# mLSTM input and keys transposed by VectorE in 32x32 blocks and exchanged through memory

### What is the reference?

```python
xm_c = silu(conv4(xm)).reshape(B, S, H_ML, DH_IN)      # DH_IN = 256
xv = xm.reshape(B, S, H_ML, DH_IN)                     # the raw input, without the convolution
q = einsum('bshc,hck->bshk', xm_c, wq) * DK ** -0.5    # DK = 128
k = einsum('bshc,hck->bshk', xm_c, wk)
v = einsum('bshc,hcv->bshv', xv, wv)                   # DV = 256
# chunkwise matrix memory; over a chunk it comes to
s = einsum('bthk,bshk->btsh', q, k) * w_intra
C_new = decay * C + einsum('bsh,bshv,bshk->bhvk', wk, v, k)
n_new = decay * n + einsum('bsh,bshk->bhk', wk, k)
h = (s @ v + w_inter * (q @ C)) / max(|s.sum() + w_inter * (q @ n)|, exp(-m))
```

### What was edited?

Raw input: VectorE turns the six tiles of each part in 32x32 blocks as soon as it reaches them, GpSimd stores the turned blocks to memory and reads them back with the block rows and columns exchanged, and ScalarE and VectorE then make the high and the low part from what was read, out of SBUF instead of PSUM. Keys of heads 1 to 6: VectorE turns the k product in PSUM in 32x32 blocks, and they go through memory in the same way; heads 0 and 7 keep TensorE's transposes. In the turned heads ScalarE copies only the own keys out of PSUM. The k product runs over the first half of the columns with all its terms, then over the second, and only the second waits until the values have left bank 3. The low part of the state's sum has 256 columns instead of 258. A mask's memset goes from GpSimd to VectorE, and buffers are laid out anew.

```diff
--- before.py
+++ after.py
+        with ExitStack() as st2:
+            x_moved = sb_in(st2, "x_moved", [P, QUADS, STATE_KC, 2, QUAD])
+        xt_lo = sb_in(st, "xt_lo", [P, QUADS, STATE_KC, 2, QUAD], F32R)
...
+    turned_d = nc.dram_tensor("x_turned_rows", (P, QUADS * STATE_KC * 2 * QUAD), F32, kind="Internal").ap()
+    exchanged = turned_d.rearrange("(i k) (j w) -> j k i w", k=QUAD, j=QUADS)
+    k_turned_d = nc.dram_tensor("k_turned_rows", (P, COLS), F32, kind="Internal").ap()
+    k_exchanged = k_turned_d.rearrange("(i k) (j w) -> j k i w", k=QUAD, j=QUADS)
+    k_turned, k_moved = k_quads[:, 0], k_quads[:, 1]
...
+        def exchange_keys(h):
+
+            pool.wait_ge(k_turn_ok, TURNED.index(h) + 1)
+            pool.dma_start(k_turned_d, k_turned.rearrange("p j c f -> p (j c f)")).then_inc(k_move_ok, 16)
+            pool.wait_ge(k_move_ok, 16 * MOVES * TURNED.index(h) + 16)
+            for j in range(QUADS):
+                quadrant = k_moved[j * QUAD:(j + 1) * QUAD].rearrange("p i c f -> p i (c f)")
+                pool.dma_start(quadrant, k_exchanged[j]).then_inc(k_move_ok, 16)
+
         pool.wait_ge(rows_st, 16)
         pool.wait_ge(used, used_by("pair", KB - 1))
         for h in range(2):
             head_rows(h)
+        def exchange_quadrants(h):
+
+            pool.wait_ge(x_turn_ok, 2 * h + 2)
+            pool.dma_start(turned_d, x_turned[:].rearrange("p j c b f -> p (j c b f)")).then_inc(x_move_ok, 16)
+            pool.wait_ge(x_move_ok, 16 * MOVES * h + 16)
+            for j in range(QUADS):
+                quadrant = x_moved[j * QUAD:(j + 1) * QUAD].rearrange("p i c b f -> p i (c b f)")
+                pool.dma_start(quadrant, exchanged[j]).then_inc(x_move_ok, 16)
+
+        exchange_quadrants(0)
...
+            if h in TURNED:
+                exchange_keys(h)
             pool.wait_ge(cend_ok, h + 1)
             pool.dma_start(c_d[h], cend[:]).then_inc(c_st, 16)
+            if h + 1 < HEADS:
+                exchange_quadrants(h + 1)
             if h + 2 < HEADS:
                 pool.wait_ge(rec_ok, 4 * h + 3)
                 head_rows(h + 2)
...
-            for c in range(STATE_KC):
-                if h and c % 2 == 0:
-
-                    pe.wait_ge(*((cend_ok, h), (cst_ok, 2 * h), (gt_out, h))[c // 2])
-                    if h <= A_HEADS and c in (2, 4):
-                        pe.wait_ge(branch_a, 2 * h - 2 + c // 2)
-                for b in range(2):
-                    at = c % 2 * DV + b * P
-                    mm = nc.tensor.transpose(ps[:, 4 + c // 2, at:at + P], xm_raw[:, b, TAIL + c * P:TAIL + (c + 1) * P],
-                                             small[:, S_ID:S_ID + P])
-                if c in (3, STATE_KC - 1):
-                    mm.then_inc(v_mm, 1)
 
             ready(name)
             pe.wait_ge(z_out, h + 1)
-            pe.wait_ge(v_out, 3 * h + 1)
-            long_product(2, [(w_parts(name, b * P), C[b]) for b in range(2)],
-                         lambda b: pe.wait_ge(xclo_ok, 2 * h + b + 1)).then_inc(k_mm, 1)
-
-            pe.wait_ge(xt_lo_ok, 2 * h + 1)
+            for half in range(2):
+                if half:
+                    pe.wait_ge(v_out, h + 1)
+                cols = slice(half * HALF, (half + 1) * HALF)
+                for b in range(2):
+                    pe.wait_ge(xclo_ok, 2 * h + b + 1)
+                    for t, (wp, xp) in enumerate(terms(w_parts(name, b * P), C[b])):
+                        mm = nc.tensor.matmul(ps[:, 2 + half, :], wp, xp[:, cols], start=(b == 0 and t == 0),
+                                              stop=(b == 1 and t == 2))
+            mm.then_inc(k_mm, 1)
+
+            if h:
+                pe.wait_ge(cend_ok, h)
             for b in range(2):
                 for t, (wp, xp) in enumerate(terms(w_parts(name, (2 + b) * P), C[b])):
                     mm = nc.tensor.matmul(ps[:, 4, 0:Q_COLS], wp, xp[:, COLS - Q_COLS:], start=(b == 0 and t == 0),
@@ -785,13 +819,13 @@
                 branch_b(TAIL0)
 
             pe.wait_ge(k_out, 2 * h + 1)
-            for c in range(KEYS):
-                mm = nc.tensor.transpose(long_b[:, c * P:(c + 1) * P], kf[:, c * P:(c + 1) * P], small[:, S_ID:S_ID + P])
-            mm.then_inc(kt_mm, 1)
-
+            if h not in TURNED:
+                for c in range(KEYS):
+                    nc.tensor.transpose(long_b[:, c * P:(c + 1) * P], kf_all[:, c * P:(c + 1) * P], small[:, S_ID:S_ID + P])
             pe.wait_ge(q_out, h + 1)
+            kf_own = kf[:] if h in TURNED else kf_all[:, OWN_K0 * P:]
             for c in range(OWN_KC):
-                mm = nc.tensor.matmul(ps[:, 4, Q_COLS + c * OWN:Q_COLS + (1 + c) * OWN], kf[:, (OWN_K0 + c) * P:(OWN_K0 + c + 1) * P],
+                mm = nc.tensor.matmul(ps[:, 4, Q_COLS + c * OWN:Q_COLS + (1 + c) * OWN], kf_own[:, c * P:(c + 1) * P],
                                       qs[:], start=True, stop=True)
             mm.then_inc(s_mm, 1)
...
                 pe.wait_ge(kt_out, 3 * h + 3)
-                pe.wait_ge(xt_lo_ok, 2 * h + 2)
-                pe.wait_ge(v_one, 4)
+                pe.wait_ge(xt_lo_ok, XT_STEPS * (h + 1))
+                if h:
+                    pe.wait_ge(cst_ok, 2 * h)
+                    if h <= A_HEADS:
+                        pe.wait_ge(branch_a, 2 * h)
                 for c in range(STATE_KC):
-                    k, x = (k_pre[:, c, :], kp_lo[:, c, :]), (xt[:, c, :], xt_lo[:, c, :])
-                    for t, (kp, xp) in enumerate(terms(k, x)):
-                        mm = nc.tensor.matmul(ps[:, 5, 0:XW], kp, xp, start=(c == 0 and t == 0),
-                                              stop=(c == STATE_KC - 1 and t == 2))
+                    low = xt_lo[:, :, c, :, :].rearrange("p i b f -> p b i f")
+                    for t, (kp, xp) in enumerate(((k_pre, xt[:, c, :]), (k_pre, low), (kp_lo, xt[:, c, :]))):
+                        mm = nc.tensor.matmul(ps[:, 5, 0:DV if t == 1 else XW], kp[:, c, :], xp,
+                                              start=(c == 0 and t == 0), stop=(c == STATE_KC - 1 and t == 2))
                 mm.then_inc(state_mm, 1)
...
-            for part, (out, bank, n) in enumerate(((vo, 3, OWN_KC), (xt[:, 0:4, :], 4, 4), (xt[:, 4:, :], 6, STATE_KC - 4))):
-                act.wait_ge(v_mm, 3 * h + part + 1)
-                if part == 0 and h:
-                    act.wait_ge(num_mm, h)
-                if part == 0 and h == 0:
-
-                    act.wait_ge(hout_ok, 2 * KB)
-                out_v = flat(bank, 1 if bank == 3 else 2).rearrange("p (c v) -> p c v", v=DV)[:, 0:n, :]
-                a(out[:, :, 0:DV], out_v, ACT.Copy, v_out)
+            act.wait_ge(v_mm, h + 1)
+            if h:
+                act.wait_ge(num_mm, h)
+            else:
+
+                act.wait_ge(hout_ok, 2 * KB)
+            a(vo[:, :, 0:DV], ps[:, 3, :].rearrange("p (c v) -> p c v", v=DV), ACT.Copy, v_out)
             if h == 0:
                 act.wait_ge(gelu_dve, 1)
                 a(fl(gl[:]), fl(gl[:]), ACT.Tanh, gelu_act, scale=GELU_C * GELU_K)
             act.wait_ge(k_mm, h + 1)
-            a(kf[:], long_b, ACT.Copy, k_out)
+            if h in TURNED:
+                a(kf[:], long_b[:, OWN_K0 * P:], ACT.Copy, k_out)
+            else:
+                a(kf_all[:], long_b, ACT.Copy, k_out)
             act.wait_ge(used, used_by("kqv", h))
...
+            act.wait_ge(x_move_ok, 16 * MOVES * (h + 1))
+            for b in range(2):
+                a(xt[:, :, b * P:(b + 1) * P].rearrange("p c (i f) -> p c i f", f=QUAD),
+                  x_moved[:, :, :, b, :].rearrange("p i c f -> p c i f"), ACT.Copy, xt_hi_ok)
...
-                    dve.wait_ge(v_mm, 3 * ((a - KB) // 2))
+                    dve.wait_ge(x_turn_ok, 2 * ((a - KB) // 2))
                 tt(into[:, TAIL:], long_a, rstd[:], ALU.mult, a_out)
...
-        def xt_low(h, part):
-            c0, c1, bank = ((0, 4, 4), (4, STATE_KC, 6))[part]
-            dve.wait_ge(v_out, 3 * h + part + 2)
+
+        def turn_quadrants(h):
+
             if h:
                 dve.wait_ge(state_mm, h)
-            out_x = flat(bank, 2).rearrange("p (c v) -> p c v", v=DV)[:, 0:c1 - c0, :]
-            tt(xt_lo[:, c0:c1, 0:DV], out_x, xt[:, c0:c1, 0:DV].bitcast(F32), ALU.subtract, xt_lo_ok)
-
-        xt_low(0, 0)
+            for b in range(2):
+                V.transpose(x_turned[:, :, :, b, :].rearrange("p j c f -> p c j f"),
+                            xm_raw[:, b, TAIL:TAIL + STATE0].rearrange("p (c j k) -> p c j k", c=STATE_KC, k=QUAD)
+                            ).then_inc(x_turn_ok, 1)
+
+        def xt_low(h):
+
+            dve.wait_ge(xt_hi_ok, 2 * h + 2)
+            tt(xt[:, :, DV:VW], ones_of(1), ones_of(1), ALU.mult, xt_lo_ok)
+            tt(xt[:, :, VW:], ones_of(1), ones_of(1), ALU.subtract, xt_lo_ok)
+            for b in range(2):
+                high = xt[:, :, b * P:(b + 1) * P].bitcast(F32).rearrange("p c (i f) -> p i c f", f=QUAD)
```

(84 more changed lines are left out.)

### What does the profiler show before the change?

The page is one execution under the profiler, slowest core; times in us unless marked ns, Lnnn a source line. Parts: engine busy times, 40 slices in busy tenths (PEclk is TensorE's granted clock), DMA queues, the critical chain, the costliest instruction groups (busy, mean ns, idle before and its releaser), DMA issues.

```text
span 704.6 us, 10548 instructions; the slowest of 8 cores (701.7 to 704.6 us)
## 1 busy us (share of the span) xinstructions
PE 688.2 (98%) x4302; PEld 625.8 (89%) x4302; DVE 436.1 (62%) x651; ACT 301.2 (43%) x409; POOL 28.8 (4%) x46
## 2 busy tenths in 40 slices
PE   8999999999999999999999999999999999999994
PEld 7888888888888988889889898888999999999993
DVE  4998999987879957658576595876842131110111
ACT  5837997777865533333334333443410211110011
POOL 2400000000100000000000000000100000000000
PEclk9999999999999999999999999999999999999997
DMA  8734444433241361612516233141659999999002
GB/s 252 247 107 120 127 127 127 128 101 115 52 120 31 89 139 40 158 52 90 132 46 157 51 92 86 34 126 50 169 183 287 336 328 333 339 322 343 13 1 34
DMA packets 31007, 100.14 MB, mean 142 GB/s; under 512 B 4008, under 2 KB 6080, under 8 KB 30960
## 3 DMA queue, kind: packets, MB, share of 16 engines
q1 hardware_dynamic: 28768, 94.51, 44.4%
q0 software_dynamic: 1648, 4.66, 3.4%
q10 hardware_dynamic: 544, 0.30, 0.3%
HBM read 97.75 MB, written 1.71 MB: 141 GB/s over the span
## 4 chain that ended last, share of the span: by engine, by line
PE 91%; DMA 3%; DVE 3%; issue 1%; ACT 1%; SPq 0%; DVEq 0%; ACTq 0%
PE ps L566 40%; PE ps L576 38%; PE ps L810 2%; DMA w_raw<-in_w 2%; PE ps L754 2%; PE ps L765 1%; DMA x_raw<-in_x_t 1%; PE ps L608 1%; PE ps L616 1%; PE ps L789 1%; PE ps L861 1%; PE ps L827 1%; PE ps L835 1%; PE ps L779 1%; DVE conv L1204 1%
## 5 line engine op out<-in xcount | busy, mean ns | idle before, releaser
L566 PE MATMUL ps<-u,w_hi 128*128 128x512 f32 x736 | 198.8, 392 | 0.2
L566 PEld LDWEIGHTS ps<-u,w_hi 128*128 128x128 f32 x736 | 136.7, 188 | 28.8 <-issue 1.3
L566 PE MATMUL ps<-u,w_lo 128*128 128x512 f32 x368 | 113.5, 390 | 0.0
L576 PE MATMUL ps<-u_own,w_raw 128*128 128x148 f32 x640 | 84.5, 289 | 0.0
L576 PEld LDWEIGHTS ps<-u_own,w_raw 128*128 128x128 f32 x640 | 82.5, 190 | 0.9
L566 PEld LDWEIGHTS ps<-u,w_lo 128*128 128x128 f32 x368 | 69.1, 188 | 14.6
L1204 DVE SCALAR_TENSOR_TENSOR conv<-xm_raw,small,conv 128x1024 f32<-128x1024 f32 x48 | 61.6, 1284 | 4.7 <-ACT conv L907 1.1
L907 ACT ACTIVATE conv<-xm_raw,small 128x1024 f32<-128x1024 f32 x16 | 19.9, 1245 | 74.6 <-DVE xm_raw L1207 74.6
L1207 DVE TENSOR_TENSOR xm_raw<-ps,rstd 128x1024 f32<-128x1024 f32 x16 | 19.6, 1224 | 42.1 <-PE ps L566 35.2
L1207 DVE TENSOR_TENSOR hid<-t_act,ps 128x148 f32<-128x148 f32 x32 | 9.9, 308 | 52.3 <-ACT t_act L907 52.3
L1207 DVE TENSOR_TENSOR w_lo<-w_raw,w_hi 128x1024 fp32r<-128x1024 f32 (+3 forms) x33 | 34.9, 1056 | 4.9 <-ACT w_hi L907 4.9
(11 more groups left out here) (260 smaller groups left out, 1244.1 us busy)
## 6 DMA issues: line engine op xcount, KB each, us to landing
w_raw<-in_w SPq DMA_DIRECT2D x91, 512.0 KB, 5.1
tail_p<-in_w SPq DMA_DIRECT2D x38, 512.0 KB, 18.7
tail_u<-in_w SPq DMA_DIRECT2D x16, 512.0 KB, 16.6
tail_s<-in_w SPq DMA_DIRECT2D x16, 512.0 KB, 16.1
x_raw<-in_x_t SPq DMA_DIRECT2D x8, 512.0 KB, 12.0
w_raw<-in_w SPq DMA_DIRECT2D x8, 256.0 KB, 4.3
w_v<-in_w SPq DMA_DIRECT2D x8, 256.0 KB, 4.5
rb<-out_rows POOLq DMA_DIRECT2D x8, 223.0 KB, 5.1
```

The source lines that it names most:

```text
L566: mm = nc.tensor.matmul(ps[:, bank + half, :], wp, xp[:, half * HALF:(half + 1) * HALF], start=(k == 0 and t == 0), stop=(k == len(pairs) ...
L576: mm = nc.tensor.matmul(out, w[:, k * P:(k + 1) * P], x(k), start=(first and k == 0), stop=(last and k == KB - 1))
```

### How fast was the old version?

| | before |
|---|---|
| median of 3 runs | 705.33 us (704.69 to 705.76) |
| the profiled execution | 706.51 us, span 704.6 us on core 5 (the cores: 701.7 to 704.6) |
| busy: TensorE, weight load, VectorE | 688.2 us (98%), 625.8 us (89%), 436.1 us (62%) |
| busy: ScalarE, GpSimd | 301.2 us (43%), 28.8 us (4%) |
| DMA | 100.14 MB, mean 142 GB/s |
| the chain that ended last | PE 91%, DMA 3%, DVE 3%, issue 1%, ACT 1% |

### What did the forecast say?

TensorE, 98% busy, was taken to bound the kernel. From 705 us, 7 us gained by the x transposes and 20 us lost to late keys gave 718; it took 717 us, range 699 to 735.

### Did it help?

Change in run time: +8.3%.

The kernel takes 764.73 us (763.52 to 777.77, 5 runs) against 705.33 us before. The ratio of the runs is 1.083, with a 95% interval of 1.081 to 1.085: 59 us slower. That lies far outside the range of 699 to 735 us.

What follows compares the result with a forecast made beforehand.

Steps and rivals of the forecast that it cites:

- x's term of the sum: The x exchange through memory may hold the first long copy by a microsecond or two; nothing counted in the sum.
- the same wait: VectorE's wait for the late keys in turned heads: wanted at 401.44, forecast to arrive near 406.
- The keys: Heads 1 to 6: keys' store queues behind next head's rows and state; about 3.4 us a head reach TensorE, 20 us.
- The key transposes: Dropped in heads 1 to 6, 6.2 us; they only fill a gap behind VectorE's copy, so counted as nothing.
- The x transposes: Removed from TensorE: 1.25 us each in heads 0 to 4, about 6 us, plus 1 us in heads 5 to 7; together 7.
- this place: Heads 5 to 7: the k product reads the second low input part earlier and meets VectorE; gain counted as 1 us.

### Why was the prediction wrong?

**The cause.** The kernel is 59 us slower (764.73 against 705.33 us) because the raw input's way through memory is long and its result stood ahead of a copy that frees TensorE's banks. In head 4 of the trace the blocks are turned at 405.0 us, stored by 410.7, and read back by 418.9; ScalarE's high and VectorE's low part follow, and only then comes VectorE's copy of the long block, 1.15 us, for which TensorE had been waiting since 419.2. With the turned x used without its store and reads, and all else as in the changed kernel, the time was 718.92 us: 45.8 us came from x's transfers alone. With the keys' transfers left out as well it was 704.34 us, so the other 14.6 us were theirs. With x alone through memory and the keys on TensorE it was 763.09 us, nearly the whole.

**Which side.** Slower was forecast, and for a reason that exists: two dependent transfers against VectorE's order. But the forecast of 717 us put 20 us on the keys and "a microsecond or two" a head on x.

**The step that failed: x's term of the sum.** The prediction gave the x exchange one or two microseconds in front of the same wait and put nothing for it into the sum. The waits measured 4.9 us a head in six heads, 29.4 us, 18.6 us in head 7 and 4.6 us in head 0. The transfers' part was within reach: a landing of about 5 us for the store, 2.2 us of issues and 4 to 5 us for the last read stood in the prediction's own sum for the keys. For x the passes of ScalarE and VectorE, which took 1.6 and 2.0 us, come on top. The sum had to be made against the end of the first long block, where the copy was wanted: in head 4 that end came 13.5 us after the turn, and the copy could begin only 17.5 us after it. The place decided it: with x alone through memory and its low part moved behind the copy in heads 1 to 6, the time fell from 763.09 to 732.74 us, though the transfers came as late as before. A value that is needed one long block later had stood ahead of one that is needed at once.

**Missing: the clock.** After a wait of 4.6 us in head 4 TensorE ran at a granted clock of 0.50, the lower of its two levels (1.2 of 2.4 GHz), for over 4 us, and four matmuls of 512 columns took 2.05 us instead of 1.15. Over the long blocks that is 13.7 us (208.8 and 117.2 us against 198.8 and 113.5). The prediction had no term for it. Where waits were at most 0.9 us behind that block, the blocks' mean stayed at 392 ns. The Trainium skill, TensorE: Matmul & The Clock Gate, section on HAM oscillation, tells of transfers waited for inside a loop, after which the clock is halved each time; the trace agrees, with 0.50 in head 4 and 0.50 to 0.62 in the 4 us behind each of the six waits.

**Missing: heads 7 and 0.** The prediction looked alone at the six heads whose keys are turned. In head 7 no long block covers the exchange, its store took 10.7 us beside loads of the weights of the end, with the DMA engines 0.98 busy from 540 to 561 us, and VectorE had x's low part ahead of the keys' products. That was one wait of 18.6 us, and the kernel with x's low part moved in heads 1 to 6 kept 16.3 us of it. With x not exchanged 1.3 us were left, and the 4.6 us of head 0 were gone.

**The keys: right in mechanism, too large in size, and hidden.** The prediction had them leave behind the next head's rows and state and cost TensorE 3.4 us a head, 20 us. With the keys alone through memory they left there and came 3.5 us late at VectorE in head 4, but only 1.4 us of it reached TensorE, which waited 10.0 us for them in six heads, half of the forecast. That the kernel took 720.63 us, 15.3 us over the kernel before and so near the 20 us, is partly luck: behind the two longest waits the clock, for which the prediction had no term, was at 0.60 and 0.55. In the changed kernel the keys added only 1.6 us to x's 763.09 (764.73), because TensorE was held up ahead of them. Two late chains do not add up here.

**The key transposes: right.** They were counted as free, as they filled a gap behind VectorE's copy. Without them TensorE waited 5.4 us in six heads, 0.9 us each, for 6.2 us of busy time dropped, which was about 5.2 us on TensorE's timeline.

**The x transposes: 7 us was too much.** The estimate of 1.25 us a head on TensorE's path was right (1.23 us from start to start in head 4), but most of it came back as waits. With neither x nor keys exchanged the kernel took 704.34 us, ratio 0.998 (0.997 to 1.000). Of the 18 us of busy TensorE work dropped, about 15 us on its timeline, about 1 us is left, with all transfers out: beside the 5.4 us there are 2.7 us in heads 5 to 7 where the k product meets VectorE's low input part (the prediction had named this place), 3.1 us for the state's sum and 1.3 us in head 7. So nothing of the 18 us could have paid for any lateness.

### What carries over to other kernels?

Work on the busiest engine that fills a gap is free: look for what the next long instruction really waits for, and take only what stands beyond that. A way through memory is a chain (turn, store, landing, issues, reads, further passes); in every stage, the last one too, lay its end against the next thing that the receiving engine has to do for others, not only against the use of the result. And in an engine's fixed order a late operand blocks what stands behind it: put what frees another engine's buffers ahead of it, which was worth 30 us here.

### What did the runs show of the hardware?

- A store of 768 KB and four reads of 192 KB, issued by GpSimd, landed in 5.4 and 4.9 us (medians), the store in 10.7 us where the engines were 0.98 busy. The Trainium skill, DMA: Bandwidth & Descriptors, section Anatomy of one DMA, gives a fixed part of about 2 us and the bytes over 436 GB/s; an estimate for 768 KB by that is 3.8 us. The trace has 1.4 times that, and decides.
- VectorE turned 128x768 elements of 4 bytes in 0.96 us in SBUF and 128x1024 out of PSUM in 1.24 us, about as long as its multiply of that size, 1.22 us. So the turn itself is cheap. The Trainium skill, VectorE: DVE Perf Modes, section The three transpose paths, says of it that it makes 32x32 blocks only, where TensorE's way makes a full 128x128 transpose. The case agrees: the blocks had to be exchanged through memory, and x's transfers cost 45.8 us.
- Eight tiles of 128x128 on TensorE took 1.03 us of busy time in the kernel before; one whole key exchange, with the keys alone through memory, ran from 405.61 to 415.7 us, about 10 us.
